# Conv-FFN up-projection: two chunk pairs with eight block products in place of three

**Trace summary.** One profiled execution on the slowest core, in us unless ns is written; L12 is line 12 of the kernel. 1 busy time (PEld: TensorE's weight loads), 2 busy tenths in 40 slices (PEclk: granted clock), 3 DMA queues, 4 the chain that ended last, 5 costly groups with the idle time before them and its releaser, 6 DMA issues. The chain is left out here.

```text
span 2580.1 us, 38551 instructions
## 1 busy us (share of the span) xinstructions
PE 2512.9 (97%) x13686; PEld 2210.9 (86%) x13686; DVE 1566.4 (61%) x3084; ACT 1335.4 (52%) x2950; POOL 1134.9 (44%) x1019
## 2 busy tenths in 40 slices
PE   7899899999999999999999999999999999999999
PEld 6799789998788888888889999989987888888887
DVE  5799787762655545589851114656437454556986
ACT  5678676662344344444455556767524444444443
POOL 3034455422467777600124444556216777773000
PEclk9999999999999999999999999999999999999999
DMA  6000000021122322264631110333302222233556
GB/s 214 17 34 25 30 5 10 12 80 50 49 74 74 98 74 78 95 227 151 191 133 41 49 50 21 80 93 80 128 17 74 74 82 90 74 98 130 185 167 200
DMA packets 113404, 222.83 MB, mean 86 GB/s; under 512 B 12400, under 2 KB 49440, under 8 KB 111680
## 3 DMA queue, kind: packets, MB, share of 16 engines
q1 hardware_dynamic: 113216, 220.37, 26.7%
HBM read 174.13 MB, written 36.76 MB: 82 GB/s over the span
## 5 line engine op out<-in xcount | busy, mean ns | idle before, releaser
L907 PE MATMUL banks<-XH,WH 128*128 128x512 f32 x608 | 236.5, 389 | 0.0
L907 PE MATMUL banks<-XH,WL 128*128 128x512 f32 x608 | 236.5, 389 | 0.0
L907 PE MATMUL banks<-XL,WH 128*128 128x512 f32 x608 | 236.5, 389 | 0.0
L814 POOL TENSOR_TENSOR WL<-WRB,WH 128x512 fp32r<-128x512 f32 x108 | 141.6, 1320 | 91.6 <-ACT WH L703 82.4
L703 ACT ACTIVATE WH<-WF 128x512 fp32r<-128x512 f32 x76 | 48.1, 632 | 251.6 <-POOL WF L827 251.6
L907 PE MATMUL banks<-XQH,WH 128*128 128x512 f32 x456 | 177.4, 389 | 0.0
L907 PE MATMUL banks<-XQH,WL 128*128 128x512 f32 x456 | 177.4, 389 | 0.0
L907 PE MATMUL banks<-XQL,WH 128*128 128x512 f32 x456 | 177.4, 389 | 0.0
L814 POOL TENSOR_TENSOR WL<-WR,WH 128x512 fp32r<-128x512 f32 x98 | 128.8, 1325 | 73.8 <-ACT WH L703 73.8
L1682 DVE TENSOR_SCALAR QVAR<-SSQ 128x4 f32<-128x4 f32 x64 | 23.4, 365 | 194.9 <-ACT JUNK L1405 194.9
L907 PEld LDWEIGHTS banks<-XH,WH 128*128 128x128 f32 x608 | 114.1, 188 | 23.9
(11 more groups left out here) (514 smaller groups left out, 8128.0 us busy)
## 6 DMA issues: line engine op xcount, KB each, us to landing
WF<-in_down SPq DMA_DIRECT2D x110, 256.0 KB, 2.7
WR<-in_up SPq DMA_DIRECT2D x44, 512.0 KB, 5.0
WRB<-in_up SPq DMA_DIRECT2D x44, 512.0 KB, 4.4
hidden<-Y SPq DMA_DIRECT2D x44, 512.0 KB, 6.3
HT<-HC SPq DMA_DIRECT2D x224, 64.0 KB, 2.0
SA<-in_down SPq DMA_DIRECT2D x44, 256.0 KB, 3.0
SB<-hidden SPq DMA_DIRECT2D x44, 256.0 KB, 3.0
QWR<-in_qkv SPq DMA_DIRECT2D x7, 1536.0 KB, 6.7
```

What stands on the lines that cost most here:

```text
L814: pool.tensor_tensor(out_, src, hi.bitcast(F32), ALU.subtract).then_inc(signal, 1)
L907: mm = pe.matmul(bank(p, to), w[:, n % SLOTS, b * P:(b + 1) * P], x[:, b, :], start=(first and b == 0 and w is WH and x is XH[i]), stop=(b ...
```

**Timings so far.**

| what | value |
|---|---|
| median of 3 runs | 2585.24 us (2582.27 to 2588.23) |
| profiled execution's own time | 2581.87 us |
| its span | 2580.1 us |
| busy share of TensorE / VectorE / ScalarE / GpSimd | 97% / 61% / 52% / 44% |
| granted TensorE clock, mean | 0.992 |
| matmuls of seven products on XH (L907), each of three forms | x608 in both layers, mean 389 ns |
| making a weight's low part on GpSimd (L814) | mean 1320 ns |
| making a weight's high part on ScalarE (L703) | mean 632 ns |
| convolution tap on VectorE (L1020), 128x1023 | mean 1279 ns |

**Reference program.**

```python
def conv_ffn(h, w_up, conv_w, conv_b, w_down):      # D_MODEL 1024, D_FF 2816
    u = h @ w_up                                    # (1024, 1024) @ (1024, 5632)
    y = conv_b
    for j in range(CONV_WIDTH):                     # 3, causal, per channel
        y = y + conv_w[j] * _shift(u, CONV_WIDTH - 1 - j)
    a, g = jnp.split(y, 2, axis=-1)
    return (jax.nn.silu(g) * a) @ w_down
```

**Modification.**

`FIRST` goes from 3 to 2, so pair 2 is made of seven products in place of eight in each of the two layers. T3 is now made on VectorE, between T2 and T4, and the low parts of T1 to T4 are all made there, in the order of the products that read them. Pair 1's last products come in the order (2, 1, 3) in place of (1, 2, 3), so the operand whose place T1 and T2 take is read out earlier. TensorE no longer waits for all low parts ahead of the first seven-product pair, but ahead of each product for those of its own operand. Pair 2's weight parts, biases and silu are placed anew on ScalarE.

```diff
-FIRST = 3
+FIRST = 2
...
-                 + [(0, q, k) for q in (2, 3) for k in (0, 1)] + [(1, q, k) for q in (1, 2, 3) for k in (0, 1)]
-                 + [(2, q, k) for q in (2, 3, 0, 1) for k in (0, 1)])
+                 + [(0, q, k) for q in (2, 3) for k in (0, 1)] + [(1, q, k) for q in (2, 1, 3) for k in (0, 1)])
...
                 if k == 1 and p == 1:
-                    act.wait_ge(t_dve, 8)
-                    act.wait_ge(t_pool, 4)
+                    act.wait_ge(t_dve, 12)
...
             classic_high(1, 2, 3)
-            classic_high(2, 0, 1)
+            weights_high(2, 0)
             bias(0, 1)
             bias(0, 0)
-            t_high(T3, t_pool, 0)
+            weights_high(2, 1)
+            act.wait_ge(product_done, classic_done(1, 2, 1))
+            t_high(T1, t_dve, 0)
             silu(0)
-            t_high(T4, t_dve, 8)
-            classic_high(2, 2, 3)
-            weights_high(3, 0)
+            t_high(T2, t_dve, 4)
+            weights_high(2, 2)
+            t_high(T3, t_dve, 8)
+            weights_high(2, 3)
+            t_high(T4, t_dve, 12)
+            weights_high(2, 4)
             bias(1, 1)
-            bias(1, 0)
-            weights_high(3, 1)
-            silu(1)
-            act.wait_ge(product_done, classic_done(2, 2, 1))
-            t_high(T1, t_dve, 0)
-            t_high(T2, t_dve, 4)
-            weights_high(3, 2, 3, 4)
-            bias(2, 1)
-            weights_high(3, 5)
+            weights_high(2, 5)
...
             classic_low(1, 2, 3)
-            for b in range(4):
-                pool.wait_ge(t_dve, b + 1)
-                pool.tensor_tensor(TF[T3][:, b, :], B22F[:, b, :], TF[T3][:, b, :], ALU.subtract).then_inc(t_pool, 1)
-            classic_low(2, 0, 1)
-            for b in range(4):
-                subtract(XL[T3][:, b, :], b + 1, TF[T3][:, b, :], XH[T3][:, b, :], t_lo_pool, t_hi)
-            classic_low(2, 2, 3)
...
                 pe.wait_ge(w_lo, n + 1)
+                if p == FIRST and i in (T1, T2, T3, T4):
+                    pe.wait_ge(t_lo, 4 * (i - T1 + 1))
...
-                if (p, q, k) == (2, 2, 0):
-                    pe.wait_ge(gated, 1)
                 classic(p, q, k)
...
-            pe.wait_ge(t_lo_dve, 12)
-            pe.wait_ge(t_lo_pool, 4)
...
             t_made(T1, TF[T3], B11F, 0)
             t_made(T2, B22F, TF[T1], 4)
+            dve.wait_ge(x_lo_pool, 2)
+            t_made(T3, B22F, TF[T3], 0)
             t_made(T4, B21F, TF[T2], 8)
             gate_taps(0)
             value_taps(0)
+            t_low(T1, 0)
             gate(0)
-            t_low(T4, 4)
-            gate_taps(1)
-            value_taps(1)
-            gate(1)
-            t_low(T1, 8)
-            t_low(T2, 12)
+            t_low(T2, 4)
+            t_low(T3, 8)
+            t_low(T4, 12)
```

More of the change, by code:

```diff
@@ L479, in ffn_phase @@
         x_scaled, x_hi, x_lo_pool, x_lo_dve = sem("x_scaled"), sem("x_hi"), sem("x_lo_pool"), sem("x_lo_dve")
-        t_dve, t_pool, t_hi, t_lo_dve, t_lo_pool = (sem("t_dve"), sem("t_pool"), sem("t_hi"), sem("t_lo_dve"),
-                                                    sem("t_lo_pool"))
+        t_dve, t_hi, t_lo = sem("t_dve"), sem("t_hi"), sem("t_lo")
         product_done, copied, mixed = sem("product_done"), sem("copied"), sem("mixed")
@@ L991, in t_low @@
                     dve.tensor_tensor(XL[i][:, b, :], TF[i][:, b, :], XH[i][:, b, :].bitcast(F32),
-                                      ALU.subtract).then_inc(t_lo_dve, 1)
+                                      ALU.subtract).then_inc(t_lo, 1)
             def u2(p):
```

**Outcome.** The kernel needs nearly the same time, 0.43% more.

| what | before | after |
|---|---|---|
| median (runs) | 2582.66 us (6) | 2594.94 us (6) |
| ratio after to before, 95% interval | | 1.0043 (1.003 to 1.0056) |
| span of the profiled execution | 2580.1 us | 2593.1 us |
| span from the first up-projection matmul of the second layer to the kernel's last instruction | 639.40 us | 643.89 us |
| first layer, first up-projection matmul to first down-projection matmul on tile BR0 | 434.5 us | 438.9 us |

The 24 matmuls are gone (13662 in place of 13686), yet each feed-forward layer is longer, by 4.4 and 4.5 us.

What follows compares the result with a forecast made beforehand. TensorE was taken to bound the kernel: 12 matmuls fewer a layer, 2.72 us each layer, 5.44 us in both, less a few tenths, with no new wait. Forecast 2580.0 us, range 2576.0 to 2585.0.

Steps and rivals of the forecast that it cites:

- the 5.4 us of 24 matmuls: Both feed-forward layers' up-projections: 12 matmuls fewer in each, 2.72 us a layer, 5.44 us in both, if no new wait appears.
- ScalarE's high parts: Second layer, ScalarE: four high parts cost 2.18 us; T1 is high at 75, T2 at 79.5, T3 at 82.3, T4 at 85.
- VectorE's sums start at 1957.85 and cost 0.62 us each, so sixteen end near 1968.: Second layer, VectorE: the sixteen block sums that make T1 to T4, at 0.62 us each, end near 1968 us.
- The mixing sum was predicted for 1994: Second layer, VectorE: pair 1's taps and gate leave pair 2's mixing sum at about 1994, needed at 1997.5.
- the margin of 3.5 us: Second layer: pair 2's mixing sum on VectorE comes some 3.5 us before TensorE needs it.
- Its list of what pair 2 needs: Second layer: T1's parts at 1986.6, T2's at 1989, T3's at 1992, T4's and the second mixing sum at 1997.5.
- The rival that was named: VectorE beside busy GpSimd takes 1.19 us a block; mixing sum up to 8 us late, about 2591 us; chance 0.07.
- the row that the prediction quoted for two low parts at 2.38 us: VectorE's timeline before the change, [rows 3]; 2.38 / 2 gave 1.19 us a block beside a busy GpSimd.
- GpSimd loses eight operations and has room.: GpSimd around the seven-product pair: the change takes eight operations from it, so it has room.

**Why the prediction was wrong.**

The prediction was 2580.0 us (2576.0 to 2585.0), faster by the 5.4 us of 24 matmuls. Measured were 2594.94 us, and 2591.68 us in a second set of runs, against 2582.66 and 2583.12 us of before.

**The main cause.** VectorE's subtractions with both operands in on-chip memory (SBUF) slow down while GpSimd does the same kind of work, and the prediction priced them as if GpSimd were idle. VectorE makes the operand sums T1 to T4 and then their low parts, sixteen blocks of 128x512 each, while GpSimd makes weight sums and low parts. T2 to T4 took 15.1 us (4.68 + 3.58 + 6.88) in place of 7.5, and the sixteen low parts 14.7 us (3.59 + 11.07) in place of 9.8. The slow blocks were there before the change too (T2 in 4.68 us, T4 in 6.89), but they cost nothing, because TensorE had pair 2's eight classic products to do meanwhile, 21.8 us (96 matmuls of 0.227). The change took this lead away and moved T3's eight blocks to VectorE. So pair 2's first mixing sum, with which VectorE begins to combine that pair's products, came after TensorE needed it. With the same instructions on VectorE, but GpSimd's operations cut from 512 to 16 columns in that stretch, every block took 0.61 to 0.63 us, the waits in the seven-product pairs went, and the kernel took 2578.83 us.

**What held.** A matmul costs 0.227 us in a row of matmuls, and twelve fewer in a layer are worth 2.7 us: with GpSimd's work cut in this way the second layer was 2.76 us shorter than before (636.64 against 639.40). ScalarE's high parts were never late by themselves; no new wait of TensorE ends on ScalarE or on a weight of pair 2.

**The step that failed.** "VectorE's sums start at 1957.85 and cost 0.62 us each, so sixteen end near 1968." The 0.62 us is T1's price, 2.48 / 4, taken from a stretch in which GpSimd was idle, and used for all sixteen sums and for the low parts. The next rows of the same timeline have T2 at 4.68 / 4 = 1.17 us and T4 at 6.89 / 4 = 1.72 us. After the change the sixteen took 17.3 us (1966.38 to 1983.69) in place of the predicted 9.9. The mixing sum was predicted for 1994, 3.5 us ahead of TensorE's need, and ended at 2011.3. The whole layer lay 8.5 us later in that profile, so the true lateness is 8.8 us. Less the margin of 3.5 us that is 5.3 us, which is what the three new waits cost together (1.14 + 0.38 + 3.74, below).

**What the prediction had no term for.** Its list of what pair 2 needs did not have pair 0's gate, which cost 1.14 us; in the changed order T1's low parts (3.59 us) stand ahead of it. Whether the order alone would bring this wait back down was not run. Nor did it have the lower clock after a long wait, which cost 1.7 us.

**The rival that was named.** The prediction's slower case had this mechanism, at 1.19 us a block and about 2591 us, and it got 7 in 100. The evidence for it stood in the trace of before, and in the row that the prediction quoted for two low parts at 2.38 us. That 2591 us lies so near the measured times is in part luck: the 32 blocks took 1.01 us on average (17.62 us for the sums and 14.66 for the low parts), less than its price, and the lower clock, which it left out, made up for that.

**"GpSimd loses eight operations and has room."** The first half is wrong as a balance: T3's eight operations left GpSimd, but pair 2 as seven products needs four weight sums and seven low parts there in place of four low parts. GpSimd ran 1017 instructions after and 1019 before, one fewer in each layer. Nor is room the point. With T3's sums and low parts put back on GpSimd, VectorE had eight blocks fewer, but the kernel took 2593.87 us: T2 rose to 5.78 us, and eight low parts took 13.16 us, more than twelve took before the move. Work moved from one of the two engines to the other still ran against the one it left.

**The sum, second layer** (first profile): 2.72 us saved; 1.14 us lost at the gate of pair 0 (a matmul at 1993.41 that would have come at 1992.27), 0.38 us at T3's low parts (2002.08 against 2001.70), 3.74 us at the mixing sum (2011.35 against 2007.61), and 1.7 us because twelve matmul steps after that took 4.43 us in place of 2.72. Together that is 4.2 of the 4.5 us measured; the rest is in the first steps after the two shorter waits and after the slow matmuls. When the mixing sum alone was moved ahead of pair 1's taps, the long wait and the slow steps went, and the kernel took 2586.02 us: still not faster than before, since the gate's wait stayed and a new one of 0.8 us a layer came.

**What isn't the change.** Of the 13.0 us between the first two profiles, 3.7 us lie in attention code ahead of the first layer's up-projection, for the most part where TensorE ran at a lower granted clock (0.74 from 312 to 325 us). A second profile of the same kernel has no such stretch and ran in 2591.68 us. The change costs 8.9 us by its two layers in the first profiles (4.4 and 4.5), and 8.6 to 12.3 us by the two sets of medians.

**What to carry to other kernels.**

Price an operation from a row in which the other engines do what they will be doing after the change; the cheapest row of its kind here was the one where the neighbour was idle. When two engines slow each other, moving work between them need not shorten anything, as it did not here: count their operations together, as 1.7 us for a pair of blocks here, and ask whether the sum fits the lead. A margin of 3.5 us behind a queue of 32 blocks, most of them beside GpSimd's work, was none. Work that is slow but hidden shows its price only when the lead over it is taken away.

**What the runs showed of the hardware.**

- VectorE and GpSimd, both subtracting 128x512 float32 blocks from and to SBUF without a gap, went in step: in the kernel before, four blocks of T4 took 6.89 us beside four of T3 on GpSimd in 6.86 us, 1.72 us each, where alone they cost 0.62 and 1.30 us. That is a little less than the two in turn, 1.92 us. The Trainium skill, on the page "SBUF — State Buffer", section "Who interferes with whom", says that a VectorE instruction with two SBUF inputs contends with a GpSimd instruction that reads SBUF, and that one with at most one SBUF input, outside the modes that use both ports, does not. The trace agrees with both: the taps, which read PSUM and one SBUF tensor, took 2.59 us for two of 1023 columns after the change both with GpSimd idle (from 1986.12) and beside three low parts on GpSimd (from 2019.36), and those low parts took 3.80 us, 1.27 each, no more than alone.
- Waits of TensorE of 3.5 to 3.6 us were followed by seven and eight matmuls at 1.2 GHz (granted 0.50) in the two layers of the changed kernel's first profile, and by thirteen and seven in its second; the eight cost 1.7 us; the waits of 1.0 and 0.2 us were followed by full clock. In the attention code a wait of 1.5 us was followed by the lower clock in one profile of the changed kernel and not in the other, so the length of the wait alone does not decide it.
